# Weight sums of a paired up-projection in other PSUM banks and another order, and ungated GpSimd residues

### What does this kernel compute?

```python
def swiglu(x, w_gu, w_down):
    gate, up = jnp.split(x @ w_gu, 2, axis=-1)
    return (jax.nn.silu(gate) * up) @ w_down

for l in range(DEPTH):                      # DEPTH = 2, D_MODEL = 1024, D_FF = 2816
    x = x + 0.5 * rmsnorm(swiglu(rmsnorm(x, n[0]), w1_gu[l], w1_down[l]), n[1])
    m, S_a, S_r = mixer(rmsnorm(x, n[2]), ...)
    x = x + rmsnorm(m, n[3])
    x = x + 0.5 * rmsnorm(swiglu(rmsnorm(x, n[4]), w2_gu[l], w2_down[l]), n[5])
```

### What does the change do?

Sums 1, 2 and 4 of pairs 2 and later move from PSUM banks 1, 0 and 2 to banks 6, 5 and 1. TensorE therefore waits, ahead of terms 5 and 6 of pair n, for the residues of sums 2 and 1 of pair n+1, and ahead of term 1 for that of sum 4. VectorE makes sum 1 ahead of sum 3, and sum 4 right behind sum 2; what it waits for ahead of a sum follows the new banks. GpSimd's residues lose three extra waits: for sum 1 of the next pair, and for the last input residue. In window 0, ScalarE and VectorE have another order, and the residue of term 2 of pair 0 moves into the window, behind the scaling of the last plain tile.

```diff
--- before.py
+++ after.py
@@ -410,9 +410,9 @@
         DVE_LOWS = ((0, 4), (0, 6), (0, 5), (0, 2), (0, 3)) + tuple((n, j) for n in range(1, NPAIR) for j in (2, 3, 4, 5))
         POOL_LOWS = ((0, 0), (0, 1), (1, 0), (1, 1)) + tuple(
             (m, j) for n in range(1, NPAIR) for m, j in ((n, 6), (n + 1, 0), (n + 1, 1)) if m < NPAIR)
-        SUM_ORDER = (3, 1, 2, 4)
+        SUM_ORDER = (1, 3, 2, 4)
         SUM_TERM = {1: 3, 2: 2, 3: 4, 4: 5}
-        SUM_BANK = ({1: 3, 2: 2, 3: 1, 4: 0}, {1: 3, 2: 2, 3: 7, 4: 4}, {1: 1, 2: 0, 3: 7, 4: 2})
+        SUM_BANK = ({1: 3, 2: 2, 3: 1, 4: 0}, {1: 3, 2: 2, 3: 7, 4: 4}, {1: 6, 2: 5, 3: 7, 4: 1})
 
         def sum_place(n, i):
 
@@ -676,12 +676,8 @@
                     with pool.Fori(1, PLAIN_GROUPS) as i:
                         group(l * GROUPS + UP[f] + i, FULL_KT)
                     for n, j in POOL_LOWS:
-                        if j == 6 and n + 1 < NPAIR:
-                            wait_sum(pool, l, f, n + 1, 1)
-                        elif j == 6:
+                        if j == 6:
                             wait(pool, h_ready, l, f * KF + TILE0 + n - 1)
-                        elif (n, j) == (1, 0):
-                            wait(pool, xb_ready, l, f * NTERM + NTERM - 1)
                         term_low(l, f, n, j)
                     with pool.Fori(0, DOWN_GROUPS - 1) as i:
                         group(l * GROUPS + DOWN[f] + i, DOWN_KT)
@@ -750,7 +746,9 @@
 
             def late_sums(n, j):
 
-                return [(n, SUM_TERM[i]) for i, bank in SUM_BANK[min(n, 2)].items() if bank == j and SUM_TERM[i] > j]
+                return [(m, SUM_TERM[i]) for m in (n, n + 1) if m < NPAIR
+                        for i, bank in SUM_BANK[min(m, 2)].items()
+                        if bank == j and (m == n and SUM_TERM[i] > j or m == n + 1 and m >= 2 and j >= 5)]
 
             def pair_terms(l, f, n):
 
@@ -1424,14 +1422,13 @@
                     pair_high(l, f, n - 1)
                     keep(l, f, n)
                 else:
+                    plain_tile(l, f, TILE0 - 1)
                     xb_split(l, f, 0)
+                    keep(l, f, n)
                     term_split(l, f, 0, 3)
-                    keep(l, f, n)
-                    xb_split(l, f, 1)
-                    plain_tile(l, f, TILE0 - 1)
-                    xb_split(l, f, 2)
                     plain_high(l, f, TILE0 - 1)
-                    xb_split(l, f, 3)
+                    for c_ in (1, 2, 3):
+                        xb_split(l, f, c_)
                 if more:
                     for j in range(6):
                         term_split(l, f, n + 1, j)
@@ -1822,10 +1819,9 @@
                     wait_c(dve, l, f, 0, {1: "u4_c22", 2: "u2", 4: "u3"}[i])
                 elif i == 3:
                     wait_term(dve, l, f, n - 1, 4)
-                elif i == 2:
-                    wait(dve, kept_ready, l, f * NPAIR + n - 1)
-                else:
-                    wait_c(dve, l, f, n - 1, "c11" if i == 1 else "u2")
+                else:
+                    m, which = {1: (n - 2, "c21"), 2: (n - 2, "c12"), 4: (n - 1, "c11")}[i]
+                    wait_c(dve, l, f, m, which)
 
             def term_sum(l, f, n, i):
 
@@ -1902,15 +1898,15 @@
                     take_c(l, f, n - 1, "c21")
                     pair_product(l, f, n - 1)
                     if more:
+                        term_sum(l, f, n + 1, 1)
                         term_sum(l, f, n + 1, 3)
                     pair_low(l, f, n - 1)
                     take_c(l, f, n, "c11")
                     if more:
-                        term_sum(l, f, n + 1, 1)
                         term_sum(l, f, n + 1, 2)
+                        term_sum(l, f, n + 1, 4)
                     take_c(l, f, n, "u2")
                     if more:
-                        term_sum(l, f, n + 1, 4)
                         term_low(l, f, n + 1, 2)
                         term_low(l, f, n + 1, 3)
                     take_c(l, f, n, "u3")
@@ -1922,13 +1918,14 @@
                         term_low(l, f, n + 1, 5)
                 else:
                     plain_scale(l, f, TILE0 - 1)
+                    term_low(l, f, 0, 2)
+                    plain_product(l, f, TILE0 - 1)
                     xb_low(l, f, 3)
                     term_low(l, f, 0, 3)
+                    plain_low(l, f, TILE0 - 1)
                     xb_low(l, f, 4)
-                    plain_product(l, f, TILE0 - 1)
+                    take_c(l, f, n, "c11")
                     xb_low(l, f, 5)
-                    plain_low(l, f, TILE0 - 1)
-                    take_c(l, f, n, "c11")
                     take_c(l, f, n, "u2")
                     xb_low(l, f, 6)
                     take_c(l, f, n, "u3")
@@ -1950,9 +1947,11 @@
                     plain_low(l, f, t)
                     if t in behind:
                         behind[t]()
-                for i in SUM_ORDER:
-                    term_sum(l, f, 0, i)
-                for j in (4, 6, 5, 2):
+                term_sum(l, f, 0, 1)
+                term_sum(l, f, 0, 3)
+                term_sum(l, f, 0, 2)
+                term_sum(l, f, 0, 4)
+                for j in (4, 6, 5):
                     term_low(l, f, 0, j)
                 for n in range(NPAIR):
                     pair_window(l, f, n)
```

### What does the profiler show before the change?

How to read it: one execution, slowest core, us unless ns; L and a number is a source line. 1 busy time by engine, 2 the same in 40 slices (tenths; PEclk the granted TensorE clock), 3 DMA queues, 4 the chain that set the end, 5 groups by cost and what they waited for, 6 DMA issues and landing times.

```text
span 2153.6 us, 43008 instructions
## 1 busy us (share of the span) xinstructions
PE 2114.0 (98%) x17095; PEld 2086.0 (97%) x17095; DVE 1309.5 (61%) x1995; ACT 941.5 (44%) x1727; POOL 862.3 (40%) x708
## 2 busy tenths in 40 slices
PE   8999999999999999999999999999999999999998
PEld 8999999999989999999999999999999899999998
DVE  5988700587368888840189885007863788888202
ACT  5455433442344554543354444234424454544333
POOL 3433344443315433344544334453432345233442
PEclk9999999999999999999999999999999999999999
DMA  5234442322234233442423345332222343344422
GB/s 151 79 106 131 142 144 85 94 79 74 65 97 137 70 89 115 132 157 86 117 61 89 109 124 169 115 110 65 81 68 60 97 138 89 89 119 122 156 87 75
DMA packets 389341, 224.54 MB, mean 104 GB/s; under 512 B 9780, under 2 KB 380264, under 8 KB 387880
## 3 DMA queue, kind: packets, MB, share of 16 engines
q1 hardware_dynamic: 372208, 213.19, 33.5%
q10 hardware_dynamic: 16952, 8.81, 1.4%
HBM read 200.41 MB, written 21.56 MB: 103 GB/s over the span
## 4 chain that ended last, share of the span: by engine, by line
PE 89%; DVE 6%; issue 2%; ACT 1%; POOL 1%; DMA 0%; SPq 0%; DVEq 0%; POOLq 0%; ACTq 0%
PE ps L715 54%; PE ps L772 29%; PE ps L947 1%; DVE x L1992 1%; DVE y L1986 1%; DVE xb L1797 1%; POOL w_lo L636 1%; DVE xs_lo L1748 1%; PE ps L1109 0%; PE ps L1126 0%; PE ps L1021 0%; ACT o_hi L1627 0%; DMA x_tok<-in_x_prompt_dram 0%; DVE ps L1838 0%; PE ps L1048 0%
## 5 line engine op out<-in xcount | busy, mean ns | idle before, releaser
L636 POOL TENSOR_TENSOR w_lo<-raw,w_hi 128x384 fp32r<-128x384 f32 (+1 forms) x452 | 558.8, 1246 | 676.0 <-ACT w_hi L1315 675.9
L1315 ACT ACTIVATE w_hi<-raw 128x384 fp32r<-128x384 f32 (+1 forms) x452 | 246.8, 559 | 455.6 <-PE ps L715 451.8
L772 PE MATMUL ps<-xb,w_hi 128*128 128x272 f32 x2048 | 393.6, 290 | 7.5 <-DVE w_lo L1852 7.4
L715 PE MATMUL ps<-xs_hi,w_hi 128*128 128x288 f32 (+1 forms) x1568 | 345.0, 292 | 4.7 <-DVE xs_lo L1748 4.2
L715 PE MATMUL ps<-xs_hi,w_lo 128*128 128x288 f32 (+1 forms) x1568 | 340.6, 288 | 0.0
L715 PE MATMUL ps<-xs_lo,w_hi 128*128 128x288 f32 (+1 forms) x1568 | 339.7, 288 | 0.0
L772 PEld LDWEIGHTS ps<-xb,w_hi 128*128 128x128 f32 x2048 | 326.4, 191 | 9.1 <-DVE w_lo L1852 8.2
L772 PE MATMUL ps<-xb,w_lo 128*128 128x272 f32 x1024 | 298.2, 291 | 0.0
L715 PEld LDWEIGHTS ps<-xs_hi,w_hi 128*128 128x128 f32 x1568 | 257.2, 189 | 12.0 <-DVE xs_lo L1748 6.2
L715 PE MATMUL ps<-h_hi,w_lo 128*128 128x256 f32 x1272 | 267.2, 289 | 0.0
L715 PE MATMUL ps<-h_lo,w_hi 128*128 128x256 f32 x1272 | 266.1, 288 | 0.0
(11 more groups left out here) (264 smaller groups left out, 3768.2 us busy)
## 6 DMA issues: line engine op xcount, KB each, us to landing
raw<-in_w_gu_dram SPq DMA_DIRECT2D x176, 512.0 KB, 4.1
raw<-in_w_in_dram SPq DMA_DIRECT2D x56, 512.0 KB, 3.7
raw<-in_w_down_dram SPq DMA_DIRECT2D x64, 384.0 KB, 3.4
raw<-in_w_down_dram SPq DMA_DIRECT2D x64, 320.0 KB, 3.2
h_away<-low_away SPq DMA_DIRECT2D x44, 272.0 KB, 4.4
h_lo<-h_away SPq DMA_DIRECT2D x8, 1088.0 KB, 7.7
raw<-in_w_out_dram SPq DMA_DIRECT2D x16, 512.0 KB, 3.9
ret_state<-in_state_ret_dram SPq DMA_DIRECT2D x8, 512.0 KB, 6.5
```

The costliest lines, as they stand in the source:

```text
L636: pool.tensor_tensor(lo, raw[:, u, k0:k0 + n, :], hi.bitcast(F32), ALU.subtract)\
L715: mm = pe.matmul(bank_part(bank, a), w, v[:, k, TOK[a]], start=(start and n == 0), stop=(stop and n == 2))
L772: mm = pe.matmul(ps[:, j, 0:TH], w[j][:, k, :], xb[:, c_, part, k, :], start=(k == 0 and m == 0), stop=(k == KH - 1 and m == 2))
L1315: act.activation(hi, raw[:, u, k0:k0 + n, :], ACT.Copy).then_inc(hi_split, 1)
```

### What were the times without the change?

| | |
|---|---|
| time, median of 3 | 2155.37 us (2154.72 to 2155.73) |
| profiled execution: time, span | 2155.37 us, 2153.6 us |
| TensorE busy | 2114.0 us, 98% |
| VectorE / ScalarE / GpSimd busy | 1309.5 / 941.5 / 862.3 us |
| mean granted clock of TensorE | 0.995 |
| first FFN's paired stage | about 92 to 262 us |
| VectorE, one sum of two quarters in `raw` (L1838), 64 of them | median 0.70 us, longest 1.79 us |
| VectorE, product of h (L1881), 64 of them | 0.72 to 0.73 us |

### What was predicted before the run?

The prediction took TensorE to run gapless in stride, with VectorE, delayed by GpSimd meetings, making it wait 2.2 us in each of 56 pairs: 123 us more, to 2280 us. Range 2165 to 2390 us, 0.87 slower.

### Faster or slower?

Run time went up by 0.6%.

The changed kernel takes 2168.24 us (2167.69 to 2168.77), against 2155.4 us before: 12.8 us more, a ratio of 1.006 with a 95% interval of 1.0042 to 1.0078. It is slower, and by a tenth of what was forecast; the time lies at the sum that the prediction gave for the case "without meetings", 2168 us. The profiled execution took 2166.24 us (before: 2155.37 us), so the traces have to show 10.9 us, and the last 2 us are the difference between this execution and the median.

The account below looks back on a forecast made before the run.

Parts of the forecast that it names:

- without meetings: Paired up-projection: the case in which GpSimd's residues do not meet VectorE's operations on two SBUF operands, 2168 us.
- In stride TensorE has no gap: Paired up-projection: TensorE runs gapless at some 10.5 us per pair; at most about 4 us per FFN, 15 us, winnable.
- The stall of 1.8 us in pair 1 is not removed: Pair 1: window 0 keeps its VectorE work, gains term 2's residue, and pair 1's four sums still follow; 1.8 us stall stays.
- An earlier deadline: Ahead of term 5: next pair's residue 2 due 7.5 us after pair start; about 4 us stall in pair 1, net 3 per FFN.
- GpSimd's residues are ungated: 14 pairs per FFN: GpSimd's three residues meet VectorE's two-SBUF-operand work, 3 us delay, 2.2 us PE wait each, 123 us.
- The way to be faster, 2142 us: VectorE holds its new phase, meetings fall into slack, pair 1's stall and clock dip go: 2142 us; chance of faster 0.08.

### Why the kernel became slower, and by a tenth of what was predicted

**The main cause.** In the paired stage, the sums of the weights for pair n+1 are now kept in PSUM banks 5 and 6, which terms 5 and 6 of pair n overwrite. TensorE must not start term 5 of a pair before VectorE has made the residue of the next pair's sum 2. In the old banks sum 2 lay in bank 0, and its residue was due only at the next pair's term 0, 10.5 us after the start of pair n; now it is due after five terms, 7.5 us. VectorE opens window 1, in which it finishes pair 0 and prepares pair 2, 5.4 us after TensorE has begun pair 1 (109.62 against 104.23 us), and the residue is ready 6.2 us into its window. TensorE therefore waits 3.20 us ahead of term 5 of pair 1, once in each of the four FFNs, where the kernel before had one wait of 1.8 us. That wait also takes the lag away: from window 2 on VectorE opens 0.2 us behind the pair's start, the residue is ready after 6.4 us, and TensorE does not wait again. With the new banks, their order of sums and GpSimd's new wait, but the old order in window 0, the kernel took 2166.1 us and term 5 of pair 1 started at the same moment, 115.90 against 115.94 us; with the new order in window 0 alone (old banks) it took 2156.25 us, against 2155.56 us of the kernel before beside it. The cost lies in the banks with the order that goes with them, not in window 0. Cutting 0.55 us of VectorE's work in window 1, ahead of the residue, shortened the stage by 0.57 us. What makes up the lag of 5.4 us stays open: a like cut in window 0 won nothing, as VectorE then waited 0.42 us for ScalarE.

**The sum.** A paired stage took 172.9 us before and takes 174.66 us where the clock stays up, 1.75 us more. In three of the four FFNs the granted clock fell to 0.50 behind the long wait for some 3.5 us, and the stage took 176.1 to 176.2 us, another 1.5 us. 1.75 + 3.2 + 3.25 + 3.1 = 11.3 us; the span grew by 10.8 us, and the median time by 12.8 us.

**A low clock that cost almost nothing, and one that does.** The kernel before ran at half clock for 3.5 us after its own wait of 1.8 us. With the new order in window 0 alone no wait was over 0.6 us, the granted clock stayed at 1.00 in all four stages, and yet a stage took 173.05 us: TensorE waited instead, 0.60 us for GpSimd's residue of term 6 and, at the start of pair 2, 0.39 us for VectorE's residue 2 of pair 2. Before, the half clock lay inside VectorE's lag. The kernel before shows it by itself: of 14 executions, the four with a mean granted clock of 1.000 took 2154.7 to 2155.2 us, and the ten at 0.994 to 0.997 took 2155.0 to 2156.5 us, 0.9 us more in the mean for the whole kernel. In the changed kernel the half clock begins when the lag has just been waited out in full, and the time is lost.

**The prediction, step by step.**

- *In stride TensorE has no gap, and at most 15 us can be won.* The first half holds: behind pair 1 no row of PE's timeline in the stage has idle time in front of it. The bound was too high, as half of it was the low clock, and to be rid of that won at most about 1 us.
- *The stall of 1.8 us in pair 1 is not removed.* In part: it fell to 0.56 us, and 0.56 us came in ahead of term 6 of pair 0, where VectorE's split of the last input now meets GpSimd and takes 2.03 us instead of 1.28 us, and 0.24 us ahead of term 4. The waits of windows 0 and 1 up to term 2 sum to 1.36 us against 1.8 us.
- *An earlier deadline, about 4 us of stall in pair 1, net some 3 us per FFN.* The mechanism held, and the wait was 3.20 us. The size was off as the residue was taken to come 7.2 us into VectorE's window, as before the change; in the new order it comes after 6.2 us. Net it cost 1.75 us where the clock stayed up and 3.1 to 3.25 us where it fell behind the wait. That four times 3 us met the measured time, 2168 us, is in part luck: the low clock in three of four FFNs made up for the shorter wait.
- *GpSimd's residues are ungated, meet VectorE's operations on two SBUF operands, and cost 2.2 us of wait in each of 56 pairs, 123 us.* This is the step that failed. The diff was misread: the wait for sum 1 of the next pair is not dropped but replaced by the wait for the residue of h of the pair before, and this is the last operation of the window that reads two SBUF operands. In the trace GpSimd starts 0.08 us after that residue's busy time ends, and in stride no operation of VectorE is lengthened by it. Sum 1, which used to stand behind that point, was moved ahead of it by the same change. With the gate really taken away the kernel took 2336.8 us: 1.8 us instead of 0.7 us for three operations in each window and 2.15 us of wait. The mechanism exists and its price in waits was near (2.15 us measured, 2.2 us expected), but it was not in the change. The agreement is partly luck: the delay was put at 3 us and measured 3.3 us, and by the prediction's own figures of 7.2 and 7.5 us the slack was 0.3 us and the wait 2.7 us; the slack measured 1.1 us. Even for the kernel without the gate 2280 us would have been too low, as the clock fell behind about half of the waits. The sum also left out its own deadline: 2155 + 123 is 2278 us, and with the four times 3 us it is 2290 us.
- *The way to be faster, 2142 us: stall and low clock go and the deadline falls into VectorE's slack.* It doesn't come about: the first deadline falls due in window 1, where VectorE is 5.4 us behind; it has slack, 1.1 us, only from window 2 on, after TensorE has waited.

The range reached down to 2165 us to take in the case in which GpSimd meets nothing, which turned out to be the actual one; the forecast of 2280 us rested on the misread wait.

### What carries over to other kernels?

Scratch that is borrowed from a buffer sets a deadline: it must be emptied before its owner writes again. Ask of every move by how much it brings that deadline forward, and hold this against the lag of the engine that empties it at the entry of the stage, not only in stride: here the stride had room and the entry paid 3.2 us four times. Read a removed wait together with what stands in its place and with the order of the engine that it waits on; the same three GpSimd operations cost nothing behind one semaphore and 169 us without it. And a stretch at the low clock is only worth removing where nothing else would hold TensorE up in it.

### What did the runs show of the hardware?

The granted clock fell to half behind waits of 1.8 us in four of four FFNs of the kernel before, but not behind waits of 1.57 to 1.73 us in the kernel with the new banks and the old window 0. Waits of 2.67 us had it in two of four FFNs (the kernel with the two cut products), and waits of 3.2 us in three of four, in the changed kernel and in the one with the new banks and the old window 0. In the latter it stayed low for 7 us instead of 3.5 us in one stage, and the same instructions in the same order thus took 174.41, 175.9 or 177.03 us in one execution. The Trainium skill, page "TensorE: Matmul & The Clock Gate", section "What's actually happening", calls the low rate the default state, which activity releases; that the clock fell behind waits agrees, and the two levels are those seen here, 0.50 and 1.00.

A meeting of VectorE and GpSimd lengthens both: without GpSimd's wait ahead of the residue of term 6, VectorE's sum went from 0.69 to 1.80 us and GpSimd's residue of term 6 from 1.29 to 1.59 us, and as they took turns, three meetings in a row cost VectorE 1.1 us each.
